# Later convolution taps, mean and variance, and two more low parts on VectorE, in a two-layer trunk

## What was changed

Taps: three pairs after each of the q, k and v tiles become two pairs after each of these and of the three `vtok` units, and the last after gate 0. The mean stands after gate 2 instead of before gate 0, variance and pool mix after gate 4 instead of gate 1. The low parts of gate blocks 4 and 5 (gate tiles 8 to 11) go from GpSimd to VectorE in both layers.

```diff
-                 or b[0][0] == "gate" and b[0][2] < 4 for b in blocks]
+                 or b[0][0] == "gate" and b[0][2] < 6 for b in blocks]
...
-    GATES_LN, GATES_H = 1, GT - 2 * HEADS
+    GATES_MEAN, GATES_LN, GATES_H = 2, 4, GT - 2 * HEADS
...
-        order += [("v", l, i) for i in range(QT)] + [("vtok", l, j) for j in range(3)] + [("mean", l)]
+        order += [("v", l, i) for i in range(QT)] + [("vtok", l, j) for j in range(3)]
         for g in range(GATES_H):
             order += [("gate", l, g)] + [("qk_ms", l, i) for i in QK_AFTER[g]]
+            order += [("mean", l)] if g == GATES_MEAN else []
             order += [("var", l)] + [("mix", l, i) for i in range(PT_)] if g == GATES_LN else []
...
  TensorE: the mean's matmuls go from before the gates to after gate GATES_MEAN
...
  ScalarE
-                split.before(("mean", l))
-                wait_taken(act_e, ("mean", l))
-                for c in range(CT):
-                    a_(csq[:, c, :], cy[:, c, :], ACT.Square).then_inc(centred_sq, 1)
+                def centred_squares():
+                    split.before(("mean", l))
+                    wait_taken(act_e, ("mean", l))
+                    for c in range(CT):
+                        a_(csq[:, c, :], cy[:, c, :], ACT.Square).then_inc(centred_sq, 1)
...
                 for n, i in enumerate(QK):
+                    if n == sum(len(QK_AFTER[g]) for g in range(GATES_MEAN + 1)):
+                        centred_squares()
                     if n == sum(len(QK_AFTER[g]) for g in range(GATES_LN + 1)):
                         layer_normed()
                     split.before(("qk_ms", l, i))
...
  VectorE
-                per = -(-TAPS // (3 * QT - 1))
+                per = -(-TAPS // (3 * QT + 4))
...
                     frees(("vtok", l, j), v.tensor_copy(vtok[0:n, j, :], bank[0:n, 0:ATT_W]))
-                bank = ready_unit(dve, ("mean", l))
-                ...
+                    taps((3 * QT + j) * per, per)
...
                     for i in QK_AFTER[g]:
                         norm_qk(QK.index(i))
+                    if g == 0:
+                        taps((3 * QT + 3) * per, TAPS)
+                    if g == GATES_MEAN:
+                        bank = ready_unit(dve, ("mean", l))
+                        dve.wait_ge(conv_done, (l + 1) * CT)
+                        v.tensor_tensor(cy[:, 0, :], cy[:, 0, :], bank[:, 0:L], ALU.subtract)
+                        frees(("mean", l), v.tensor_tensor(cy[:, 1, :], cy[:, 1, :], bank[:, 0:L], ALU.subtract))
                     if g == GATES_LN:
                         layer_norm()
```

More of the change, by code:

```diff
@@ L832, in _ @@
                     tr.then_inc(psum_ready, 1)
-                bank = free_unit(pe, ("mean", l))
-                for c in range(CT):
-                    pe.wait_ge(conv_done, l * CT + c + 1)
-                    mm = nc.tensor.matmul(bank[:, 0:L], mean_ones[:, :], cy[:, c, :], start=(c == 0), stop=(c == CT - 1))
-                mm.then_inc(psum_ready, 1)
                 def gate_tile(g):
@@ L850, in _ @@
                         nc.tensor.matmul(bank[:, 0:L], head_ones[:, :], qk_squares[:, i, :], start=True, stop=True).then_inc(psum_ready, 1)
+                    if g == GATES_MEAN:
+                        bank = free_unit(pe, ("mean", l))
+                        for c in range(CT):
+                            pe.wait_ge(conv_done, l * CT + c + 1)
+                            mm = nc.tensor.matmul(bank[:, 0:L], mean_ones[:, :], cy[:, c, :], start=(c == 0), stop=(c == CT - 1))
+                        mm.then_inc(psum_ready, 1)
                     if g == GATES_LN:
@@ L1495, in _ @@
                     frees(("vtok", l, j), v.tensor_copy(vtok[0:n, j, :], bank[0:n, 0:ATT_W]))
-                bank = ready_unit(dve, ("mean", l))
-                dve.wait_ge(conv_done, (l + 1) * CT)
-                v.tensor_tensor(cy[:, 0, :], cy[:, 0, :], bank[:, 0:L], ALU.subtract)
-                frees(("mean", l), v.tensor_tensor(cy[:, 1, :], cy[:, 1, :], bank[:, 0:L], ALU.subtract))
+                    taps((3 * QT + j) * per, per)
                 def take_values(h):
```

## What the kernel has to compute

```python
def mixer_block(hn, ...):
    z = hn @ w_in + b_in
    q, k, v, fgl, conv_in, pool_in, gate = jnp.split(z, ...)   # 512, 512, 512, 8, 512, 256, 3072 columns
    ...                                                        # q, k RMS-normed by head; forgetting attention, 8 heads
    y_att = att @ w_attn_o
    a, g = jnp.split(conv_in, 2, axis=-1)
    u = causal_depthwise_conv(a * jax.nn.sigmoid(g), conv_w, conv_b)   # 31 taps, 256 channels
    u = jax.nn.silu(layer_norm(u, conv_ln_g, conv_ln_b))               # a mean and a variance over the channels
    y_conv = u @ w_conv_o
    ...
    m = gts[:, :, 0] * y_att + gts[:, :, 1] * y_conv + gts[:, :, 2] * y_pool
    return m @ w_out
```

## Baseline

| | before |
|---|---|
| median of 3 runs | 1872.03 us (1868.81 to 1872.62) |
| the profiled execution's own time | 1869.08 us |
| its span | 1867.3 us |
| TensorE matmul busy | 1782.4 us, 95% |
| VectorE busy | 1411.1 us, 76% |
| ScalarE busy | 1148.6 us, 62% |
| GpSimd busy | 336.5 us, 18% |
| one low part of 128x2048 on VectorE (L1326) | 2284 ns, 39 of them |
| one low part on GpSimd (L689) | 4570 ns, 53 of them |
| one high part on ScalarE (L1107) | 1887 ns, 92 of them |

### Profiler output for the unedited kernel

The page is one execution under the profiler, slowest core; times in us unless marked ns, Lnnn a source line. Parts: engine busy times, 40 slices in busy tenths (PEclk is TensorE's granted clock), DMA queues, the critical chain, the costliest instruction groups (busy, mean ns, idle before and its releaser), DMA issues.

```text
span 1867.3 us, 26245 instructions
## 1 busy us (share of the span) xinstructions
PE 1782.4 (95%) x9882; PEld 1529.7 (82%) x9882; DVE 1411.1 (76%) x1400; ACT 1148.6 (62%) x1002; POOL 336.5 (18%) x130
## 2 busy tenths in 40 slices
PE   7899989999889988999999999999999999999997
PEld 6788889999878878887887887878878778788785
DVE  7984553550698465888888888888888888888887
ACT  4344443443434443777777777777787777777775
POOL 0224216778022510010100100101001001010010
PEclk9999999999999998999999999999999999999998
DMA  6442334555444336999999999999999999999994
GB/s 218 150 136 91 129 121 158 170 169 183 134 151 135 113 113 259 367 362 355 373 372 355 372 354 370 376 354 365 372 360 373 353 369 371 358 366 368 363 376 176
DMA packets 144253, 514.12 MB, mean 275 GB/s; under 512 B 8208, under 2 KB 81984, under 8 KB 95424
## 3 DMA queue, kind: packets, MB, share of 16 engines
q1 hardware_dynamic: 140208, 498.80, 72.2%
q0 software_dynamic: 3984, 14.45, 2.8%
HBM read 505.34 MB, written 7.88 MB: 275 GB/s over the span
## 4 chain that ended last, share of the span: by engine, by line
PE 60%; ACT 4%; DVE 4%; issue 2%; DMA 0%; ACTq 0%; POOL 0%; POOLq 0%; DVEq 0%
PE bank L1008 52%; PE bank L761 4%; PE bank L1053 1%; ACT w_hi L1272 1%; DVE w_lo L1672 1%; DVE bank L1457 1%; ACT L1280 1%; ACT L1272 1%; ACT ytok L1294 0%; PE bank L1063 0%; ACT w_hi L1107 0%; DVE w_lo L1326 0%; DVE gates L1554 0%; PE bank L1026 0%; DMA out_y<-ytok,slot_now 0%
## 5 line engine op out<-in xcount | busy, mean ns | idle before, releaser
L1672 DVE TENSOR_TENSOR w_lo<-raw,w_hi 128x2048 fp32r<-128x2048 f32 x381 | 869.8, 2290 | 145.6 <-ACT w_hi L1272 143.9
L1272 ACT ACTIVATE w_hi<-raw 128x2048 fp32r<-128x2048 f32 x378 | 724.4, 1919 | 226.4 <-PE bank L1008 226.3
L1008 PE MATMUL bank<-w_hi,xg_hi 128*128 128x512 f32 x1008 | 404.5, 401 | 8.8 <-DVE w_lo L1672 7.7
L1008 PE MATMUL bank<-w_hi,xg_lo 128*128 128x512 f32 x1008 | 398.9, 396 | 0.0
L761 PE MATMUL bank<-hn_hi,w_hi 128*128 128x272 f32 (+1 forms) x1152 | 345.3, 300 | 20.2 <-DVE hn_lo L1350 8.6
L761 PE MATMUL bank<-hn_hi,w_lo 128*128 128x272 f32 (+1 forms) x1152 | 335.8, 291 | 0.0
L761 PE MATMUL bank<-hn_lo,w_hi 128*128 128x272 f32 (+1 forms) x1152 | 335.4, 291 | 0.0
L689 POOL TENSOR_TENSOR w_lo<-raw,w_hi 128x2048 fp32r<-128x2048 f32 (+1 forms) x53 | 241.4, 4570 | 250.4 <-ACT w_hi L1107 250.4
L1008 PE MATMUL bank<-w_lo,xg_hi 128*128 128x512 f32 x1008 | 276.0, 395 | 0.0
L761 PEld LDWEIGHTS bank<-hn_hi,w_hi 128*128 128x128 f32 x1152 | 222.2, 193 | 28.7 <-issue 18.9
L1008 PEld LDWEIGHTS bank<-w_hi,xg_hi 128*128 128x128 f32 x1008 | 189.4, 188 | 58.5 <-DVE w_lo L1672 14.7
(11 more groups left out here) (267 smaller groups left out, 1802.0 us busy)
## 6 DMA issues: line engine op xcount, KB each, us to landing
raw<-in_w_e SPq DMA_DIRECT2D x381, 1024.0 KB, 7.1
raw<-in_w_in SPq DMA_DIRECT2D x42, 1024.0 KB, 5.1
raw<-in_w_ff_gate SPq DMA_DIRECT2D x11, 1024.0 KB, 5.3
raw<-in_w_ff_up SPq DMA_DIRECT2D x11, 1024.0 KB, 5.2
raw<-in_w_ff_down SPq DMA_DIRECT2D x10, 1024.0 KB, 5.0
raw<-in_w_out SPq DMA_DIRECT2D x8, 1024.0 KB, 4.8
raw<-in_w_attn_o SPq DMA_DIRECT2D x4, 1024.0 KB, 4.9
fbm<-f_rows POOLq DMA_DIRECT2D x2, 1088.0 KB, 6.7
```

What stands on the lines that cost most here:

```text
L1008: mm = nc.tensor.matmul(bank[:, :], lhs, w[:, k, c:c + BANK], start=(first and n == 0), stop=(last and n == total - 1))
L1272: a_(w_hi[:, b % SPLIT, :], raw[:, b % RAW, :], ACT.Copy).then_inc(hi_ready, 1)
L1672: v.tensor_tensor(w_lo[:, b % SPLIT, :], raw[:, b % RAW, :], w_hi[:, b % SPLIT, :].bitcast(F32), ALU.subtract).then_inc(lo_ready, 1)
```

## On the chip

New time over old: 1.0114, so slower.

| | before | after |
|---|---|---|
| median | 1872.32 us (4 runs, 1868.81 to 1873.84) | 1893.07 us (4 runs, 1892.55 to 1893.63) |
| ratio | | 1.0114, 95% interval 1.0096 to 1.0131 |
| span of the profiled execution | 1867.3 us | 1891.3 us |

The change makes the kernel 21 us slower. The spans of the two profiled executions differ by 24 us, since the one of before is among its fastest.

A forecast was written before the change was run, and what follows sets the result against it. VectorE was taken to bound both mixers. Per layer, 4.6 us added, about 4.5 of slack used and some 2 of new waits gave 2 us; twice that plus 1 for the clock made 1872 + 5 = 1877 us, range 1867 to 1884.

The forecast's parts named there:

- The idle time that the late taps were to fill: VectorE between the vtok units and after gate 0: later taps use up about 4.5 us of slack a layer.
- The price of a low part: On VectorE ahead of the scores of head 0: two low parts of 2.28 us add 4.6 us a layer.
- The first gap of TensorE: TensorE's 7.8 us wait before the transposes of v: nearly all goes, as taps of 7.6 us move away.
- They come back later, so the scores can't begin earlier: Taps return between vtok units and after gate 0; scores of head 0 begin no earlier than 132.49 us.
- The wait for ScalarE's high part: Between the centred squares and the next root of q and k: VectorE waits 1 to 2 us.
- The clock: TensorE's clock behind head 0, where a gap like the 7.8 us one now stands: 1 us more in all.
- The strongest way to the other side: VectorE misses the new wait; scores begin 2 to 3 us earlier a layer, for 1867 us; faster had 0.22.

## Afterwards

### Why the prediction was wrong

The prediction was 1877 us, in a range of 1867 to 1884; the change took 1893.07 us, ratio 1.0114 (1.0096 to 1.0131). The direction and the place were right, the size was not: it added 2 us a layer at head 0, and the traces have 9.0 us in layer 0 and 11.8 in layer 1.

**Main cause.** The two low parts a layer that went to VectorE. That edit alone on the old kernel costs 16.2 us (ratio 1.0088); taking it out of the changed kernel gives back 11.7 us of the 20.8. Each low part is 2.28 us on an engine that is full until the scores of head 0, and the second, that of gate block 5, meets GpSimd's low part of block 6. The two engines don't run these subtractions side by side: VectorE's took 5.95 us in layer 0, which ended 2.14 us after GpSimd's, and 6.53 us in layer 1, against 2.28. The second cause is the late mean and variance: with them alone, taps and low parts as of old, the kernel took 8.5 us more than the old one.

**Where the sum failed.** Two kernels between the old one and the changed one split the 20.8 us into the steps of the prediction, for both layers together. The first has mean and variance late and all else old (1878.90 us), the second the late taps too (1878.99 us):

| step | in the prediction | measured |
|---|---|---|
| mean and variance late: a wait for ScalarE | +4 | +8.5 |
| taps late as well: they fill idle time of VectorE | -9 | +0.6 |
| two low parts a layer on VectorE as well | +9 | +11.7 |
| TensorE's clock | +1 | in the others |
| sum | +5 | +20.8 |

The first measured step has an interval of some 3 us on either side, the others of 4 to 5. The first two misses are larger than that; the third isn't, and is shown by the traces and not by the launches.

**The idle time that the late taps were to fill** was the step that failed most. The prediction took 4.5 us a layer off its sum for it. The taps did fill it: in the changed kernel VectorE has no wait between the last v tile at 89.11 us and the wait for ScalarE at 113 us, where it had 4.6 us of waits before. But the prediction put at nothing what happens ahead of the gap. VectorE had not been behind in all of q and k: with two pairs of taps a tile it waits there 3.1 us for TensorE and 0.7 for ScalarE, against 0.2 before. Idle time is made ahead of the queue's backlog when work is moved behind it, and 4.6 us used less 3.6 us made leaves 1 us a layer. The test is the changed kernel with its low parts back on GpSimd: it took 1878.99 us with late taps and 1878.90 with the taps at their old pace.

**The price of a low part** failed too. The prediction took 4.6 us a layer from the mean of the kernel before, and put at nothing what GpSimd does at that moment; with the waits of 3.7 and 4.3 us it is 8.2 and 8.8 us. That GpSimd is the reason is shown: with the low part of block 6 on VectorE too, and GpSimd idle, that of block 5 took 2.29 us, and the kernel took 1886.20 us, though it had two more low parts on VectorE. In the kernel before GpSimd had three low parts in this stretch of layer 0. VectorE's low part overlapped the first by 0.3 us, and that one took 4.77 us; beside the rest VectorE ran no large subtraction of two SBUF tiles, and its reciprocals over PSUM took 1.85 us as ever. Part of the price is hidden in the changed kernel: without the low part of block 4 VectorE waits 1.43 us a layer for ScalarE's next square root.

**The first gap of TensorE** was to go nearly whole, for 7.6 us of taps taken away. It went from 7.8 to 4.3 us, since 3.6 of those 7.6 us became idle time of VectorE ahead of the gap.

**"They come back later, so the scores can't begin earlier"** was right. With the low parts on GpSimd the first gap is 4.3 us with late taps and 7.8 us with early ones, at the same time of the kernel. Closing that gap is worth nothing that can be measured while head 0 waits for the end of the same queue.

**The wait for ScalarE's high part** was forecast at 1 to 2 us a layer and stands in the trace with 2.14 and 2.17. It is the high part of gate block 4, which ScalarE makes between the centred squares and the square root of a q or k norm, whose reciprocal VectorE is to take. Making it before the centred squares took 9.8 us off the changed kernel, since VectorE then also came ahead of GpSimd in layer 0, and 5.6 us off it with the low parts on GpSimd (+9.1 to +3.5 us against the old kernel). With the low parts on GpSimd VectorE also waits 1.43 us a layer for the next root, which was in no term of the sum.

**The clock** was put at 1 us in all, for a gap of 7.8 us that was to move to head 0; the waits there are 5.5 and 5.2 us. Behind head 0 of layer 1 the clock was 0.83 in the 20 us that showed 1.00 before, after a wait of TensorE of 5.2 us instead of 2.5, and from the scores to the last mixed tile it took 2.2 us longer; in layer 0 0.7 us longer. At the start of layer 1 VectorE waited another 1.7 us for TensorE, whose clock was 0.83 in 510 to 530 us, before anything that the change touches in that layer. The kernel before has a shorter dip there (0.89 in 515 to 530 us) and no such wait. Four of the six variants have a wait of 1.5 to 1.7 us, the other two 0.5 and 0.1 us, so no edit can be named for it; it stays open.

**The sum, from rows.** A low part makes VectorE's queue 2.2 us longer from start to start. Layer 0: 4.4 of low parts, 3.7 behind GpSimd, and 1.1 by which VectorE's waits between the first tap and the scores grew (4.8 to 5.9 us: 4.6 used up, 3.6 new ahead, 2.1 new for ScalarE), 9.2 where 9.0 were measured. Layer 1: 4.4, 4.3 and 3.0 (4.7 to 7.7 us, the 1.7 us of the slower TensorE among them), 11.7 where 11.8 were measured. With 0.7 and 2.2 us behind head 0 of the two layers and 0.3 in small differences this is the 24 us between the two spans. The strongest way to the other side, scores 2 to 3 us earlier, did not come in any variant; the nearest was 0.8 us later in layer 0, with late taps, low parts on GpSimd and the high part first (1873.88 us).

### What to carry to other kernels

Before work is moved between VectorE and GpSimd, lay both timelines over each other at the place where it will stand; the mean of an undisturbed instruction is not its price there. Where an in-order queue ends in the wait that counts, sum the queue to that wait: a gap closed ahead of it gives nothing, and work moved later fills idle time behind but can leave as much ahead, so count both. When a unit is moved in the order of one engine, look at what the other engines do between its input and its output; here one high part of 1.9 us in each layer, in the wrong place, cost 3.6 us in the traces and 5.6 by the launches.

### What the runs showed of the hardware

Low parts on VectorE and GpSimd (subtractions of two SBUF tiles of 128x2048) exclude each other for their whole length, and the start decides: GpSimd first by 0.75, 0.18 and 0.03 us made VectorE's take 5.95, 6.53 and 6.68 us; VectorE first by 0.40 us made GpSimd's take 6.32 instead of 4.56. The Trainium skill, "SBUF — State Buffer", section "Who interferes with whom", has this: "Issue order, not op shape, decides who blocks", and a VectorE instruction with two SBUF inputs contends with a GpSimd one that reads SBUF. The traces agree: where VectorE came second it ended 2.14 to 2.16 us after GpSimd, and takes 2.28 alone; where GpSimd came second it ended 4.4 us after VectorE, and takes 4.56 alone.

A start that moves by 0.2 us thus decides over 4 us of the critical queue. In the changed kernel all four executions lie within 1.1 us of each other, which suggests that the order held there; one of them was traced.

A tap, which reads two SBUF tiles, seems to be caught in the same way: in the changed kernel GpSimd ran its masks at 78.68 to 83.39 us, and the group of four taps that began at 81.43 took 3.50 us instead of 1.73. The kernel before has such a group as well (4.32 us for six instead of 2.54, with masks at 79.30 to 86.38 us). No run took the masks away, so the cause is read from the times alone.
